# Gathering unscaled tokens for routed experts, with the last tokens turned first and a first pass without a scatter

**Profiler page.** How to read it: one execution, slowest core, us unless ns; L and a number is a source line. 1 busy time by engine, 2 the same in 40 slices (tenths; PEclk the granted TensorE clock), 3 DMA queues, 4 the chain that set the end, 5 groups by cost and what they waited for, 6 DMA issues and landing times.

```text
span 1654.7 us, 30440 instructions
## 1 busy us (share of the span) xinstructions
PE 1605.4 (97%) x11950; PEld 1495.6 (90%) x11950; DVE 1147.2 (69%) x1403; ACT 858.7 (52%) x1040; POOL 80.8 (5%) x73
## 2 busy tenths in 40 slices
PE   6999999999999999999999999999999989999998
PEld 6999988889999999998888999989999977888886
DVE  7656586766555665558676655568778779898887
ACT  6443444664344544444466433366545456667665
POOL 0000031000000000003100000011310000000000
PEclk9999999999999999999999999999999989999999
DMA  7766741146555476674113655645533659998993
GB/s 243 237 203 187 179 153 49 30 128 204 177 184 185 142 236 197 191 186 145 49 38 118 213 178 178 186 149 179 156 125 124 218 190 344 329 347 319 361 324 111
DMA packets 236926, 309.93 MB, mean 187 GB/s; under 512 B 51156, under 2 KB 176660, under 8 KB 236836
## 3 DMA queue, kind: packets, MB, share of 16 engines
q1 hardware_dynamic: 236224, 307.61, 57.4%
q10 hardware_dynamic: 612, 1.14, 0.2%
HBM read 307.67 MB, written 1.05 MB: 187 GB/s over the span
## 4 chain that ended last, share of the span: by engine, by line
PE 87%; DVE 5%; ACT 3%; DVEq 2%; issue 2%; DMA 0%; ACTq 0%; SPq 0%
PE psum L418 20%; PE psum L420 20%; PE psum L419 20%; PE psum L2685 3%; PE psum L2686 3%; PE psum L2687 3%; PE psum L2711 2%; PE psum L2712 2%; PE psum L2713 2%; DVE unit_low L410 1%; PE psum L2639 1%; ACT unit_high L404 1%; PE psum L865 1%; PE psum L874 1%; DVE RSTD L470 1%
## 5 line engine op out<-in xcount | busy, mean ns | idle before, releaser
L410 DVE TENSOR_TENSOR unit_low<-unit_raw,unit_high 128x2048 fp32r<-128x2048 f32 (+1 forms) x186 | 426.7, 2295 | 217.5 <-ACT unit_high L404 217.4
L404 ACT ACTIVATE unit_high<-unit_raw 128x2048 fp32r<-128x2048 f32 (+1 forms) x186 | 347.7, 1870 | 121.1 <-PE psum L420 120.8
L418 PE MATMUL psum<-UH,unit_high 128*128 128x256 f32 x1184 | 340.0, 287 | 8.9 <-DVE UL L464 6.7
L419 PE MATMUL psum<-UL,unit_high 128*128 128x256 f32 x1184 | 333.7, 282 | 0.0
L420 PE MATMUL psum<-UH,unit_low 128*128 128x256 f32 x1184 | 333.5, 282 | 0.0
L2417 DVE TENSOR_TENSOR unit_low<-unit_raw,unit_high 128x2048 fp32r<-128x2048 f32 x96 | 215.5, 2286 | 31.0 <-ACT unit_high L2413 30.4
L418 PEld LDWEIGHTS psum<-UH,unit_high 128*128 128x128 f32 x1184 | 224.9, 190 | 12.6 <-DVE UL L464 7.2
L419 PEld LDWEIGHTS psum<-UL,unit_high 128*128 128x128 f32 x1184 | 224.3, 189 | 1.6 <-issue 1.4
L420 PEld LDWEIGHTS psum<-UH,unit_low 128*128 128x128 f32 x1184 | 225.0, 190 | 0.0
L418 PE MATMUL psum<-U2H,unit_high 128*128 128x256 f32 x704 | 201.0, 285 | 2.9 <-DVE U2L L464 1.5
L420 PE MATMUL psum<-U2H,unit_low 128*128 128x256 f32 x704 | 200.0, 284 | 0.0
(11 more groups left out here) (509 smaller groups left out, 2911.2 us busy)
## 6 DMA issues: line engine op xcount, KB each, us to landing
unit_raw<-in_ffn_wg SPq DMA_DIRECT2D x44, 1024.0 KB
unit_raw<-in_ffn_wu SPq DMA_DIRECT2D x44, 1024.0 KB
unit_raw<-in_ffn_wd SPq DMA_DIRECT2D x44, 1024.0 KB
unit_raw<-in_w_in SPq DMA_DIRECT2D x36, 1024.0 KB
unit_raw<-in_expert_w_gate SPq DMA_DIRECT2D x32, 1024.0 KB, 7.1
unit_raw<-in_expert_w_up SPq DMA_DIRECT2D x32, 1024.0 KB, 7.8
unit_raw<-in_expert_w_down SPq DMA_DIRECT2D x32, 1024.0 KB, 6.8
unit_raw<-in_w_out SPq DMA_DIRECT2D x10, 1024.0 KB
```

The lines of the kernel that those rows point to most:

```text
L404: act.activation(high[s][:, 0:w], raw[s][:, 0:w], ACT.Copy).then_inc(unit_high, 1)
L410: dve.tensor_tensor(low[s][:, 0:w], raw[s][:, 0:w], high[s][:, 0:w].bitcast(F32), ALU.subtract).then_inc(unit_low, 1)
L418: pe.matmul(dst, wh, xh, start=start, stop=False, skip_group_check=True)
L419: pe.matmul(dst, wh, xl, start=False, stop=False, skip_group_check=True)
```

**Old kernel.**

| | us |
|---|---|
| median of 3 runs | 1659.24 |
| lowest, highest | 1658.98, 1659.64 |
| profiled execution, its own time | 1656.55 |
| its span in the profile | 1654.7 |
| PE busy | 1605.4 (97%) |
| DVE busy | 1147.2 (69%) |
| ACT busy | 858.7 (52%) |
| POOL busy | 80.8 (5%) |

**Reference program.**

```python
def rmsnorm_2(x, g):
    xf = x.astype(jnp.float32)
    xf = xf * lax.rsqrt(jnp.mean(xf * xf, axis=-1, keepdims=True) + EPS)
    return (xf * g.astype(jnp.float32)).astype(x.dtype)

def hier_moe(u, wg_r, bg_r, we_r, be_r, w_gate, w_up, w_down):
    b, L, d = u.shape
    t = u.reshape(b * L, d)
    p_group = jax.nn.softmax((t @ wg_r + bg_r).astype(jnp.float32), axis=-1)
    g_val, g_idx = lax.top_k(p_group, 1)
    e_logits = (t @ we_r + be_r).astype(jnp.float32).reshape(-1, N_EXPERT_GROUPS, EXPERTS_PER_GROUP)
    sel = jnp.take_along_axis(e_logits, g_idx[:, :, None], axis=1)[:, 0]
    top_v, top_i = lax.top_k(sel, TOP_K)
    top_w = jax.nn.softmax(top_v, axis=-1)
    in_w = jnp.einsum('tk,tke->te', top_w, jax.nn.one_hot(top_i, EXPERTS_PER_GROUP, dtype=jnp.float32))
    grp_w = jax.nn.one_hot(g_idx[:, 0], N_EXPERT_GROUPS, dtype=jnp.float32) * g_val
    combine = (grp_w[:, :, None] * in_w[:, None, :]).reshape(-1, N_EXPERTS).astype(u.dtype)
    out = jnp.zeros_like(t)
    for e in range(N_EXPERTS):
        h = jax.nn.silu(t @ w_gate[e]) * (t @ w_up[e])
        out = out + combine[:, e:e + 1] * (h @ w_down[e])
    return out.reshape(b, L, d)

# in second_block, h is the residual stream:
        u2 = rmsnorm_2(h, norm_ffn[l])
        h = h + hier_moe(u2, router_group_w[l], router_group_b[l], router_expert_w[l],
                         router_expert_b[l], expert_w_gate[l], expert_w_up[l], expert_w_down[l])
    return rmsnorm_2(h, norm_final)[:, N_META:]
```

**Patch.** Tokens are gathered unscaled, from XTK in place of UTF; the norm's gain is applied per feature when the gathered tokens leave PSUM, in four pieces of 128 columns on ScalarE and four on VectorE per half. GAINF, its load and GpSimd's router work go. The blocks are turned first and scored after, in two groups of four; the split of the first expert unit's low part moves behind the third residual add, and one high part on ScalarE moves back. The first pass is written out and has no scatter and no add, so Y and SELT are no longer zeroed.

```diff
@@ hybrid_pe @@
-            def to_tokens(k):
+            def turned(k):
 
                 pe.wait_ge(residual, k // 2 + 1)
                 for n in range(2):
                     mm = pe.transpose(psum[:, 4 + 2 * n + k // 4, (k % 4) * P:(k % 4) * P + P],
                                       X[:, k, META + n * P:META + n * P + P], K[:, K_ID])
-                if k == 3:
-                    mm.then_inc(QM.sem, QM.inc("x_t0"))
+                if k % 4 == 3:
+                    mm.then_inc(QM.sem, QM.inc(f"x_t{k // 4}"))
+
+            def scored(k):
                 for n in range(2):
                     mm = pe.matmul(psum[:, 0, n * 20:n * 20 + 20], X[:, k, META + n * P:META + n * P + P], WRG[:, k, :],
                                    start=(k == 0 and n == 0), stop=(k == KT - 1), skip_group_check=True)
                 if k == KT - 1:
-                    mm.then_inc(QM.sem, QM.inc("x_t1"))
+                    mm.then_inc(QM.sem, QM.inc("logits"))
...
                     if u == 7 and d == 5:
-                        for n in range(4):
-                            to_tokens(n)
+                        for k in range(4):
+                            turned(k)
+                        for k in range(4):
+                            scored(k)
...
-            for n in range(4, KT):
-                to_tokens(n)
+            for k in range(4, KT):
+                turned(k)
+            for k in range(4, KT):
+                scored(k)
@@ hybrid_dve @@
             w_low(dve, 6)
-            dve.memset(YTH[:, :].bitcast(F32), 0.0)
-            dve.memset(YTL[:, :].bitcast(F32), 0.0)
-            dve.memset(SELT[:, :].bitcast(F32), 0.0)
...
             w_low(dve, 7)
-            expert_low(dve, G2, 0)
             for j in range(4):
                 if j < 3:
                     dve.wait_ge(QM.sem, QM.at(f"out{j}"))
                 else:
+                    expert_low(dve, G2, 0)
                     dve.wait_ge(unit_used, used(G2, WU + 7))
@@ first_loads_sp @@
             sp.wait_ge(ssd_over, 1)
-            sp.dma_start(GAINF[:, :], a["norm_ffn_2_row"].to_broadcast([P, D])).then_inc(gains_in, 16)
@@ router_act @@
-            expert_high(act, 0, G2, 1, used(G2, EU - 1))
             act.wait_ge(QM.sem, QM.at("x_t1"))
...
             act.activation(XTK[:, 0, 512:D], psum[:, 5, :], ACT.Copy).then_inc(BM.sem, BM.inc("xt1"))
+            expert_high(act, 0, G2, 1, used(G2, EU - 1))
@@ router_dve @@
-            dve.wait_ge(gains_in, 32)
-            dve.wait_ge(BM.sem, BM.at("xt0"))
-            for n in range(2):
-                dve.tensor_tensor(UTF[:, n, 0:512], XTK[:, n, 0:512], GAINF[:, 0:512], ALU.mult)
             dve.wait_ge(QM.sem, QM.at("x_t1"))
...
+            dve.wait_ge(QM.sem, QM.at("logits"))
             for n in range(2):
...
-        def router_pool(pool):
-            pool.wait_ge(gains_in, 32)
-            pool.wait_ge(BM.sem, BM.at("xt1"))
-            for n in range(2):
-                ins = pool.tensor_tensor(UTF[:, n, 512:D], XTK[:, n, 512:D], GAINF[:, 512:D], ALU.mult)
-            ins.then_inc(HM.sem, HM.inc("utf"))
@@ gather_pe @@
             for half in range(2):
-                if half and isinstance(q, int):
-                    pe.wait_ge(HM.sem, HM.at("utf"))
...
-                        mm = pe.matmul(psum[:, GATHER_B[half], kk * P:kk * P + P], UTF[:, n, k * P:k * P + P], SEL[:, n, :],
+                        mm = pe.matmul(psum[:, GATHER_B[half], kk * P:kk * P + P], XTK[:, n, k * P:k * P + P], SEL[:, n, :],
@@ evacuate_act @@
+        def ffn_gain(k):
+            return GC[:, 64 + k:65 + k]
...
-                act.activation(UH[:, 4 * half:4 * half + 4, 0:P], psum[:, GATHER_B[half], :].rearrange("p (k s) -> p k s", k=4),
-                               ACT.Copy).then_inc(ug_high, 1)
+                for kk in range(4):
+                    k = 4 * half + kk
+                    ins = act.activation(UH[:, k, 0:P], psum[:, GATHER_B[half], kk * P:kk * P + P], ACT.Copy, scale=ffn_gain(k))
+                ins.then_inc(ug_high, 1)
@@ evacuate_dve @@
-                dve.tensor_tensor(UL[:, 4 * half:4 * half + 4, 0:P], psum[:, GATHER_B[half], :].rearrange("p (k s) -> p k s", k=4),
-                                  UH[:, 4 * half:4 * half + 4, 0:P].bitcast(F32), ALU.subtract).then_inc(ug_low, 1)
+                for kk in range(4):
+                    k = 4 * half + kk
+                    ins = dve.scalar_tensor_tensor(out=UL[:, k, 0:P], in0=psum[:, GATHER_B[half], kk * P:kk * P + P], scalar=ffn_gain(k),
+                                                   in1=UH[:, k, 0:P].bitcast(F32), op0=ALU.mult, op1=ALU.subtract)
+                ins.then_inc(ug_low, 1)
@@ expert_pe, and alike on ScalarE and VectorE @@
-            def one_pass(q, more):
+            def one_pass(q, more, first=False):
...
-                scatter_pe(pe, q)
+                if not first:
+                    scatter_pe(pe, q)
...
-            with pe.Fori(0, last) as q:
+            one_pass(0, True, first=True)
+            with pe.Fori(1, last) as q:
                 one_pass(q, True)
@@ expert_dve @@
-                for n in range(2):
+                for n in range(0 if first else 2):
                     add_dve(dve, q, n).then_inc(added, 1)
```

More of the change, by code:

```diff
@@ L327, in build @@
         RS = own("moe", "RS", [P, 4])
-        GAINF = own("moe", "GAINF", [P, D])
         GAINL = own("moe", "GAINL", [P, D])
@@ L343, in build @@
         assert parts["moe"] <= XS_AT
-        UTF = TMP[:, :, :].rearrange("p k t -> p (k t)")[:, 0:2 * D].rearrange("p (t d) -> p t d", t=2)
-        OTOK = UTF
+        OTOK = TMP[:, :, :].rearrange("p k t -> p (k t)")[:, 0:2 * D].rearrange("p (t d) -> p t d", t=2)
         unit_loaded = [sem(f"unit_loaded{i}") for i in range(3)]
@@ L1565, in build @@
                                       "y2", "sc_stat3", "f2", "out0", "out1", "out2",
-                                      "x_t0", "x_t1", "counts", "position_b"])
+                                      "x_t0", "x_t1", "logits", "counts", "position_b"])
         BM = Marks(sem("hybrid_act"), ["m_std", "wdt_h", "std", "m_n", "uh0", "uh1", "z0", "std0", "xg", "z1"]
@@ L1579, in build @@
                    + ["ss_sum", "group", "g_sub", "position", "plan", "t_sub", "comb"])
-        HM = Marks(sem("hybrid_pool"), ["res", "dt_s", "dA", "xdec0", "xdec1", "xd1", "sdec", "yz1", "xd2", "utf"])
+        HM = Marks(sem("hybrid_pool"), ["res", "dt_s", "dA", "xdec0", "xdec1", "xd1", "sdec", "yz1", "xd2"])
         TOK_B = (4, 5)
@@ L2611, in router_dve @@
             dve.wait_ge(QM.sem, QM.at("position_b"))
-            dve.tensor_copy(POSB[:, :], psum[:, 3, 0:T]).then_inc(y_low, 2)
+            dve.tensor_copy(POSB[:, :], psum[:, 3, 0:T])
             expert_low(dve, G2, 4)
-        def router_pool(pool):
-            pool.wait_ge(gains_in, 32)
-            pool.wait_ge(BM.sem, BM.at("xt1"))
-            for n in range(2):
-                ins = pool.tensor_tensor(UTF[:, n, 512:D], XTK[:, n, 512:D], GAINF[:, 512:D], ALU.mult)
-            ins.then_inc(HM.sem, HM.inc("utf"))
         def select(dve):
@@ L2653, in evacuate_dve @@
                 dve.wait_ge(ug_high, 2 * q + (half + 1))
-                dve.tensor_tensor(UL[:, 4 * half:4 * half + 4, 0:P], psum[:, GATHER_B[half], :].rearrange("p (k s) -> p k s", k=4),
-                                  UH[:, 4 * half:4 * half + 4, 0:P].bitcast(F32), ALU.subtract).then_inc(ug_low, 1)
+                for kk in range(4):
[3 more added lines that the diff above has]
+                ins.then_inc(ug_low, 1)
         def scatter_pe(pe, q):
             for half in range(2):
-                pe.wait_ge(y_low, 2 * q + (half + 1))
+                pe.wait_ge(y_low, 2 * q + (half - 1))
                 for n in range(2):
@@ L2667, in add_dve @@
         def add_dve(dve, q, n):
-            dve.wait_ge(scattered, 4 * q + (n + 3))
+            dve.wait_ge(scattered, 4 * q + (n - 1))
             return dve.tensor_tensor(halves(XTK[:, n, :]), psum[:, SCATTER_B[n]:SCATTER_B[n] + 2, :], halves(XTK[:, n, :]), ALU.add)
@@ L2731, in one_pass @@
                     projection(U_B, g, j, 1, q)
-                    if j == 1:
-                        pe.wait_ge(added, 2 * q + 2)
+                    if j == 1 and not first:
+                        pe.wait_ge(added, 2 * q)
                     down(g, j - 1, q, more)
@@ L2784, in one_pass @@
                         expert_high(act, q, g, PASS_UNITS + d)
-            with act.Fori(0, last) as q:
+            one_pass(0, True, first=True)
+            with act.Fori(1, last) as q:
                 one_pass(q, True)
@@ L2790, in expert_act @@
             for n in range(2):
-                act.wait_ge(added, 2 * last + (n + 3))
+                act.wait_ge(added, 2 * last + (n + 1))
                 act.activation(psum[:, 0:2, :], halves(XTK[:, n, :]), ACT.Square, accum_out=SS[:, n, 0:1])
@@ L2854, in one_pass @@
                         expert_low(dve, g, PASS_UNITS + d)
```

(9 more changed lines are left out.)

**Forecast.** TensorE waits for router and low weight parts until about 1369 us, then is busy, so earlier savings stay. 1.9 + 1.7 + 0.6 + 1.7 - 0.3 - 0.2, about 5.4 us less: 1653.9 us, within 1650.8 to 1657.6.

**After the run.** Run time stayed within half a per cent, down by 0.28%.

The changed kernel takes 1653.8 us (median of 9 runs, 1652.42 to 1654.86) against 1658.72 us (9 runs) for the kernel before: a ratio of 0.9972, 95% interval 0.9963 to 0.998. The medians lie 4.9 us apart; by the ratio it is about 4.6 us less (3.3 to 6.1).

A forecast was written before the change was run, and what follows sets the result against it.

The forecast's parts named there:

- turning the last four blocks ahead of their logits: Chain up to the gather: four logit groups 1.5 us, first residual freed from a split 0.8 us; counted 1.9 us together.
- GpSimd's multiplications: Router chain before the gather: two tiny VectorE operations of 0.89 and 1.15 us shorten without GpSimd, saving 1.7 us.
- a clock that might hold at the gather: At the gather: TensorE's new idle gap about 2.9 us may avoid half clock; even chances, half of 1.3 us counted.
- the four pieces at the first gather: Behind the gather: eviction adds about 0.6 us on ScalarE, 0.5 on VectorE; about 0.3 us reaches TensorE.
- the scatter and the adds: First pass: 1.9 us of matmuls and 2.35 of adds go, but the fifth unit's low part leaves only 1.7 us.
- the three later boundaries: Later pass boundaries: next unit's low part comes 0.6 us later against 0.65 us slack; about 0.2 us lost in all.
- The way in which it might not have come out faster: Pieces cost far more than a quarter each, four gathers lose 1.3 us each, clock stays down: 1659 us.

**Why the prediction was right on the whole, and where a step missed.**

The forecast was 1653.9 us, 5.4 us less than before, and the changed kernel took 1653.8 us, about 4.6 us less than the kernel before in the runs compared (ratio 0.9972, 0.9963 to 0.998). From ScalarE's first high part of the expert weights, the mark that the traces share, to the end it is 4.47 us less. That the forecast met the time to 0.1 us is luck: the sum was 0.8 us too large, and the kernel before, 1659.24 us in its first three runs, took 1658.72 us over nine.

The main cause is three waits taken off the chain that leads into the expert passes and through the first of them:

- GpSimd no longer multiplies the tokens by the gain. With those two multiplications put back, their result used by nobody, the end came 1.31 us later, and two VectorE operations on 8 numbers per partition took 0.60 and 1.15 us instead of 0.17. Each ended within 0.05 us of the end of a multiplication of GpSimd.
- The first pass has no scatter of zeros and no adds. With them put back the end came 1.91 us later.
- The last blocks are turned before they are scored, and one split stands behind the residual adds. With both put back the gather started 1.46 us later and the end came 0.80 us later, the rest being hidden by a gather that ran in 4.88 us instead of 5.74.

Against this stands the eviction in four pieces: evicted whole, without the gain, the kernel ended 0.79 us earlier.

These add up to 1.91 + 1.31 + 0.80 - 0.79 = 3.23 us. With the 0.66 us that the faster gather hid in the kernel with the old order, and the 0.38 us that the old order did not lose again there, because the last turning still gave its signal ahead of its own logits, it is 4.27 us of the 4.47. Two parts of the change were not tried alone: the high part that moved back on ScalarE, and VectorE's own multiplications by the gain, which went with GpSimd's.

In the kernel before, GpSimd's two multiplications end at about 1337.36 and 1338.60 us, and the two long VectorE operations at 1337.41 and 1338.63 us (timeline of GpSimd):

```profile
1336.12 2.48 POOL L2619 TENSOR_TENSOR TMP<-XTK,GAINF 128x512 f32<-128x512 f32 x2 [84.32 <-ACT XTK L2493]
```

Point by point:

- The forecast counted 1.9 us for turning the last four blocks ahead of their logits and for one split moved behind the residual adds. The total is right: from the mark the last turned half comes 1.84 us earlier. The parts are not: they were put at 1.5 and 0.8 us, 2.3 together, and 1.9 was written without a reason. The turning of the last four blocks starts 0.85 us earlier, and turning first gave only 0.99 us more, mostly because TensorE then waits 0.35 us for the last residual add before it can turn the last two blocks.
- It counted 1.7 us for GpSimd's multiplications, which made two VectorE operations long. The two operations gave back 1.70 us (0.89 + 1.15 - 2 x 0.17), but from the scaled logits to the group the chain shortened by 1.35 us (3.36 to 2.01 us), because VectorE now idles 0.42 us there. Right in mechanism, 0.35 us too large. Beside the running multiplications (1336.12 to 1338.60 us before) the two operations, each with two inputs in SBUF, took 0.89 and 1.15 us, and the reduction at 1336.28 us, which has one, 0.16 us.
- It counted 0.6 us for a clock that might hold at the gather. This step missed, and it is the main reason why the sum was too large. TensorE's idle time before the group fell from 6.0 to 2.9 us, but the granted clock was at half (0.50) for the first 4.1 us of the gather, before for 4.8 us, and ScalarE could evict the first half 3.79 us after the gather's start in both kernels. That the clock might hold over an idle of 2.9 us was the author's estimate, and the traces show no length of idle that decides it: in the kernel before, an idle of 2.34 us (552.61 to 554.95 us) was followed by a granted clock of 0.50 from 555.5 to 558.5 us, and in the changed kernel one of 4.19 us (12.69 to 16.88 us) by 1.00 up to 30 us. The worth of a full clock was set too low, not too high: with small turnings in the wait the clock stayed whole (1.00) in the profiled execution, the gather took 3.81 us instead of 5.74, and the end came 1.73 us earlier. So the forecast laid even chances on 1.3 us where 1.7 us were at stake, and the clock stayed down.
- It took off 0.3 us for the four pieces at the first gather. From the gather's start to the first projection the time rose from 5.85 to 6.15 us: right at that point. By the second expert's up projection the pieces cost 0.61 us, and perhaps up to 0.4 us more, since with whole evictions the clock happened to rise 0.8 us later.
- It counted 1.7 us for the scatter and the adds, not the 4.2 us of their durations, because the fifth unit's low part would hold TensorE. TensorE did wait 1.09 us for it, and between the first projection and the second up projection the kernel gained 1.94 us. Right in mechanism, 0.2 us too small. With scatter and adds put back alone that stretch grew by 2.05 us.
- It took off 0.2 us for the three later boundaries, where a low part that comes 0.6 us later was set against a slack of 0.65 us; that gives no wait, so the 0.2 us had no term behind them. Behind the second up projection the changed kernel takes 285.84 us against 285.42 us, 0.42 us more. With whole evictions it is 285.66 us, so the pieces are 0.18 us of that, about the size forecast, by luck: the trace after shows no wait of TensorE for a low part there, and how the pieces cost it is not shown. Of the other 0.24 us most lies in the rest of the first pass, with 46.19 us from the second up projection to the next gather against 46.01 before and 46.17 with whole evictions; its cause stays open.
- The way in which it might not have come out faster (pieces that cost far more than a quarter of the whole, at all four gathers) did not come: four pieces take 1.14 us on ScalarE where one takes 0.60, and 1.13 us on VectorE where one takes 0.69, and the later boundaries hide nearly all of it. The clock did stay down (0.50 at the gather's start), as that case had it.

With the measured sizes the sum is 1.9 + 1.35 + 0 - 0.3 + 1.94 - 0.42 = 4.5 us.

**What to carry to other kernels.**

When two engines' work overlaps on a chain of tiny operations, look for operations of one size with two durations. Here a VectorE operation took 0.17 us alone and 1.15 us beside GpSimd, where it ended within 0.05 us of the end of a multiplication of GpSimd, and the way out was to move GpSimd's work into a per-feature scale at the eviction. Removed work counts only down to the next wait behind it: 4.2 us of scatter and adds were worth 1.9 us. Differences of a few microseconds in a long kernel are read from a mark that both traces share, since unchanged code ahead of it moved by 2.8 us from one execution to the next.

**What the runs showed of the hardware.**

TensorE's clock falls at different points behind the same work. Offsets are again from ScalarE's first high part of the expert weights. TensorE goes idle at about +11.4 in the changed kernel and in the one with whole evictions, whose work is the same up to there, and these are the windows at +11.5 of the two, the changed one first:

```profile
1336.17:1336.67 0.50, 0.00 (x0) 0.00 (x0) 0.17 (x1) 0.50 (x2) 0.00 (x0) 1.00 0.13 49
```

```profile
1333.36:1333.86 0.50, 0.00 (x0) 0.00 (x0) 0.17 (x1) 0.50 (x2) 0.00 (x0) 0.68 0.03 8
```

In the one the clock is still whole (1.00) and falls to half (0.50) at about +14.3; in the other it falls to half at about +11.7. The point at which it rises again moves likewise, from +20.8 to +22.1 in the changed kernel and those derived from it whose gather began at half clock. So the clock can swallow or add a part of what is gained or lost just ahead of such a stretch: with the old order the gather started 1.46 us later and the end came 0.80 us later, its clock having risen at +20.8 where the changed kernel's rose at +21.1.

VectorE has an idle of about 0.42 us, put down to "issue", at the first operations behind the logits in the changed kernel and in all that are derived from it; the kernel before has none at that place. Its place goes by the instructions ahead of it: with three zeroings put back on VectorE it comes a drain and two multiplications earlier (timelines, first the changed kernel, then the one with scatter, adds and zeroings put back):

```profile
1337.51 0.16 DVE L2514 TENSOR_REDUCE RT<-RT 128x2 f32<-128x8 f32 x1 [0.42 <-issue]
```

```profile
1336.14 0.39 DVE L2541 SCALAR_TENSOR_TENSOR RT<-psum,RS,RB 128x20 f32<-128x20 f32 x2 [0.43 <-issue]
```

So in these two traces it keeps a position in VectorE's stream of instructions and not one operation. What happens there stays open.
